# Attention slots of a decoder layer: the router product in another PSUM bank, and the residual add ahead of the choice's piece

**Profiler page.** One profiled execution on the slowest core, in us unless ns is written; L12 is line 12 of the kernel. 1 busy time (PEld: TensorE's weight loads), 2 busy tenths in 40 slices (PEclk: granted clock), 3 DMA queues, 4 the chain that ended last, 5 costly groups with the idle time before them and its releaser, 6 DMA issues.

```text
span 1147.7 us, 15421 instructions
## 1 busy us (share of the span) xinstructions
PE 1090.9 (95%) x5617; PEld 857.7 (75%) x5617; DVE 850.5 (74%) x1208; ACT 681.8 (59%) x1003; POOL 360.8 (31%) x433
## 2 busy tenths in 40 slices
PE   5999999999869999989699999999999999999996
PEld 4999999899758888777567777777777777766664
DVE  6645354364777777667788898988988989888894
ACT  6424132231465655543477787787887877777773
POOL 2323333332441221121324424434434344222221
PEclk8999999999999999999799999999999999999998
DMA  8012030302310222324899999999999999999982
GB/s 246 3 43 68 19 92 2 92 19 83 119 24 20 92 93 93 129 93 168 309 366 368 372 369 376 373 374 376 372 372 378 365 369 358 372 357 364 371 318 62
DMA packets 77403, 253.64 MB, mean 221 GB/s; under 512 B 18832, under 2 KB 43408, under 8 KB 52752
## 3 DMA queue, kind: packets, MB, share of 16 engines
q1 hardware_dynamic: 70160, 235.85, 55.2%
q0 software_dynamic: 7168, 16.79, 6.2%
HBM read 240.03 MB, written 20.97 MB: 227 GB/s over the span
## 4 chain that ended last, share of the span: by engine, by line
PE 74%; DMA 8%; DVE 8%; ACT 4%; issue 3%; POOL 1%; SPq 0%; DVEq 0%; POOLq 0%; ACTq 0%
PE banks L2134 9%; PE banks L2136 9%; PE banks L2135 9%; DMA raw<-in_w_gate 6%; PE banks L2153 4%; PE banks L2157 4%; PE banks L2155 4%; PE banks L1528 4%; PE banks L1541 4%; PE banks L1526 4%; PE banks L1527 4%; PE banks L1543 4%; PE banks L1542 4%; PE banks L2110 2%; PE banks L1670 1%
## 5 line engine op out<-in xcount | busy, mean ns | idle before, releaser
L2054 DVE TENSOR_TENSOR wlo<-raw,whi 128x2048 fp32r<-128x2048 f32 x190 | 427.8, 2286 | 47.7 <-ACT whi L2003 47.6
L2003 ACT CAST whi<-raw 128x2048 fp32r<-128x2048 f32 x188 | 354.0, 1910 | 34.0 <-DMA raw<-in_w_gate 20.5
L1985 POOL DMA_INDIRECT out<-y_sb,table_i x32 | 152.5, 4767 | 195.7 <-ACT y_sb L2021 191.0
L2134 PE MATMUL banks<-whi,rT_hi 128*96 128x512 f32 x512 | 206.3, 403 | 3.6 <-DVE wlo L2054 2.6
L2136 PE MATMUL banks<-whi,rT_lo 128*96 128x512 f32 x512 | 202.5, 395 | 0.0
L2135 PE MATMUL banks<-wlo,rT_hi 128*96 128x512 f32 x512 | 201.4, 393 | 0.0
L2134 PEld LDWEIGHTS banks<-whi,rT_hi 128*96 128x96 f32 x512 | 82.9, 162 | 38.2 <-issue 3.8
L2136 PEld LDWEIGHTS banks<-whi,rT_lo 128*96 128x96 f32 x512 | 82.7, 161 | 36.2
L2135 PEld LDWEIGHTS banks<-wlo,rT_hi 128*96 128x96 f32 x512 | 83.3, 163 | 31.5
L1976 POOL DMA_INDIRECT rows<-xn_rows,table_i x30 | 49.0, 1634 | 179.7 <-PE banks L2110 164.5
L874 ACT ACTIVATE qk_sq<-banks 128x256 f32<-128x256 f32 x32 | 12.3, 385 | 129.1 <-PE banks L1528 129.0
(11 more groups left out here) (250 smaller groups left out, 2068.6 us busy)
## 6 DMA issues: line engine op xcount, KB each, us to landing
raw<-in_w_gate SPq DMA_DIRECT2D x64, 1024.0 KB, 21.8
raw<-in_w_up SPq DMA_DIRECT2D x64, 1024.0 KB, 21.9
raw<-in_w_down SPq DMA_DIRECT2D x64, 1024.0 KB, 23.3
c_raw<-in_w_in SPq DMA_DIRECT2D x12, 512.0 KB, 3.8
q_raw<-in_w_in SPq DMA_DIRECT2D x12, 512.0 KB, 6.6
x_stage<-in_x SPq DMA_DIRECT2D x8, 512.0 KB, 6.5
wo_raw<-in_w_out SPq DMA_DIRECT2D x2, 2048.0 KB, 7.7
h_sb<-in_x SPq DMA_DIRECT2D x8, 512.0 KB, 5.1
```

What stands on the lines that cost most here:

```text
L1985: pool.indirect_dma_start(out=s.out_rows, out_offset=bass.IndirectOffsetOnAxis(ap=s.table_i[:, e:e + 1], axis=0), in_=s.y_sb[e % 2][:], in ...
L2003: act.copy(s.w_hi[i % HI][:], s.raw[i % RING][:]).then_inc(s.hi_ready, 1)
L2054: dve.tensor_tensor(s.w_lo[i % RING][:], s.raw[i % RING][:], s.w_hi[i % HI][:].bitcast(F32), ALU.subtract).then_inc(s.lo_ready, 1)
L2134: pe.matmul(o, s.rT_hi[e % 2][:, c, :], hi[:, c4, :], start=(c == 0), stop=False)
```

**Timings so far.**

| | before |
|---|---|
| median of 3 runs | 1148.7 us (1146.43 to 1149.9) |
| profiled execution | 1149.47 us, span 1147.7 us |
| PE busy | 1090.9 us (95%) |
| DVE busy | 850.5 us (74%) |
| ACT busy | 681.8 us (59%) |
| DMA, mean | 221 GB/s; 366 to 378 GB/s in most of the second half |
| chain that ended last | PE 74%, DMA 8%, DVE 8%, ACT 4%, issue 3% |

**Reference program.**

```python
x = x + jnp.concatenate([attn_o, conv_o], axis=-1) @ w_out[l]     # h
hn2 = rms_norm(x, ffn_norm_gain[l])
# inside hier_moe(hn2, ...):
g_logits = xf @ w_group_router                                     # 4 groups
e_logits = jnp.einsum('nd,gde->nge', xf, w_expert_router)          # 4 x 8 experts
g_sel = argmax(g_logits); top_v, top_i = top_k(e_logits[g_sel], 2)
# every token goes through its 2 experts: (silu(x @ w_gate) * (x @ w_up)) @ w_down
```

**Modification.** For the first six tiles the router product goes to bank 5, columns 128 to 164, which lie between that bank's o row and turned q. With that, two waits of TensorE go: the router product no longer waits for VectorE's low half of the turned o row (`oT_ready`), and the next turn of the maps no longer waits for the copied logits. In VectorE's order each half of the sum of x and the projection (`add_x`) moves from behind the piece of normalising or choosing of its slot (`route_piece`) to in front of it. The last two tiles keep bank 4. No operation is added or taken away.

```diff
+    def routed_at(i):
+        return ps[:, 5 if i < NT - 2 else 4, 128:128 + GROUPS + E]
...
             def copy_logits(i):
-                act.activation(s.logits[:, i % 2, :], ps[:, 4, 128:128 + GROUPS + E], ACT.Identity,
+                act.activation(s.logits[:, i % 2, :], routed_at(i), ACT.Identity,
...
                 if g >= 2:
                     low_oT(g - 2)
+                i, q = fill_at(g)
+                if i is not None and q >= 2:
+                    add_x(i, q - 2)
                 route_piece(g)
...
-                i, q = fill_at(g)
-                if i is not None and q >= 2:
-                    add_x(i, q - 2)
                 if g > 1:
                     low_chunks(g)
...
             def turn_maps(g, part):
-                    i = turn_b_at(g)
-                    if i is not None:
-                        pe.wait_ge(logits_copied, i + 1)
...
             def route_tile(i, g, parts=(0, 1)):
-                if i < NT - 2:
-                    pe.wait_ge(oT_ready, g - 1)
-                else:
+                if i >= NT - 2:
                     pe.wait_ge(mapsA_copied, SLOTS_2)
-                    ins = pe.matmul(ps[:, 4, 128:128 + GROUPS + E], s.hnT[:, c, :], s.w_route[:, c, :], start=(c == 0), stop=(c == KC - 1))
+                    ins = pe.matmul(routed_at(i), s.hnT[:, c, :], s.w_route[:, c, :], start=(c == 0), stop=(c == KC - 1))
```

**Effect.** The kernel now needs 0.54% less time.

The changed kernel takes 1143.74 us (median; 1139.73 to 1146.75) where the kernel before takes 1149.9 us beside it (1146.43 to 1154.1): ratio 0.9946, 95% interval 0.9931 to 0.996, so 6.2 us faster. The profiled execution has a span of 1141.4 us (before: 1147.7).

What follows compares the result with a forecast made beforehand. TensorE was taken to set the pace in the attention slots, so only its idle time could be given back: 2.0 + 0.4 + 1.7 = 4.1 us. About 70%, 2.9 us, gave 1145.8 us, between 1141.5 and 1149.3.

Steps and rivals of the forecast that it cites:

- upper bound of 4.1 us: TensorE's idle time in the attention slots that the change could give back: 2.0 + 0.4 + 1.7 us.
- a change within 0.3%: Outcome for the whole kernel's time, given 0.51; faster by over 0.3% had 0.40, slower by over 0.3% had 0.09.
- The 30% taken off for waits that come back: In the attention slots, some removed idle time turns into other TensorE waits, so about 70% of 4.1 us was taken.
- The wait in front of the router products: TensorE stood 2.0 us over six tiles, 1.9 for the low half of the turned o row; counted as removed.
- The wait of the next turn of the maps for the logits: Behind the router products, TensorE's turn of the maps stands for the copied logits, about 0.4 us; counted as removed.
- The wait of the turn of h for the sum with x: TensorE's turn of h waited 1.7 us; the sum, now ahead of the choice's small operations, should be in time.
- TensorE's clock: Granted clock of 0.93 in the attention slots at 480 us, TensorE busy 36.47 of 40 us; no size given.
- What the slots save reaches the end: Events of the slots' last tiles release the expert weights' stream, so it moves up with them; full saving of 2.9 us.
- The strongest way to the other side: VectorE's later choice pieces delay the next slot's maxima by about 0.75 us in six slots; time near 1152 us.

**Why the prediction was right on the direction and short on the size.**

The main cause of the 6.2 us is the move of the router product to another bank with its waits gone, and not the order of the sum: the move alone took 1141.8 us, ratio 0.9938 (0.9916 to 0.9959), the order alone 1147.4 us, ratio 0.9992 (0.997 to 1.0015). Within the move the traces point to one wait: the router product no longer stands for VectorE's low half of the turned o row. With that wait alone put back into the changed kernel, the five slots that follow the second to the sixth router product went from 3.4 us of gain to 0.2, the clock fell three times again in the late slots, and the first to the last slot took 219.1 us, as before the change (219.4; 211.3 with the change). With the wait for the copied logits put back instead, the gain of those five slots stayed at 3.5 us. The measured times give that wait a smaller share: 1146.6 us with the wait for the o row back and 1144.0 us with the wait for the logits back, 2.6 us apart. Why the first of the two is still faster than the kernel before (0.9964, 0.9946 to 0.9983) is open.

The forecast was 2.9 us faster, to 1145.8 us, 70% of an upper bound of 4.1 us made of three idle times. The measured 1143.7 us lies in its range of 1141.5 to 1149.3 us, but the gain was about twice the forecast and above the bound, and no term of the sum reaches the range's lower part; that the time fell into it is partly luck. The likeliest outcome by the prediction's chances, a change within 0.3% (0.51), did not come; the time fell by 0.54%, to which it gave 0.40. The 30% taken off for waits that come back fits none of the terms: the first came back not at all, the third whole. Term by term:

- The wait in front of the router products, put at 2.0 us: mis-sized. It came from the matmuls' idle column. The weight loads of the same products had stood 3.0 us, and 3.4 us were gained, in each slot 0.01 to 0.07 us more than the weight loads had stood, but for the last slot (0.25 more). The matmuls' idle column hid part of the wait.
- The wait of the next turn of the maps for the logits, put at 0.4 us: it was there and gave nothing. The 0.4 us by "issue" in the matmuls' column still stand in the changed kernel, so they were not that wait. In the weight loads it shows in front of the turns behind the fourth to the sixth product, 0.14, 0.20 and 0.26 us, and it goes with the change; but with it put back, these idle times return and the five slots still gain 3.5 us.
- The wait of the turn of h for the sum with x, put at 1.7 us: this step failed. Moving the sum ahead of the choice's piece moves nothing that comes last: the low half of the convolution (`mc_lo`) still closes VectorE's slot, the next multiply of TensorE needs it, and a wait of 2.1 us for it stood there instead. With the order alone changed the kernel took 1147.38 us, ratio 0.9992 (0.997 to 1.0015). Behind the slots it brought the second expert's gather 0.5 us forward: from the last mix of the maps (VectorE's, one in each slot) to that gather the traces show 34.0 us in all kernels with the new order and 34.5 to 34.7 in those without, and a wait of 0.7 us for the last maps is gone. At the second expert's first product the spread between traces is larger than that: 51.8 to 52.9 us behind the last mix with the new order, 52.4 to 53.7 without.
- TensorE's clock: the prediction named the clock of 0.93 in the stretch from 480 to 520 us and made no term of it. In the traces this was the largest omission. In both traces of the kernel before, the granted clock fell from 1.00 to 0.50 three times between 470 and 525 us, in slots where TensorE waited 0.5 to 1.1 us several times; in the trace of the kernel after it did not, and the four slots where the drops had been were 4.9 us shorter. With idle products put into the waits, and every wait kept, the drops went too and the slots were 4.6 us shorter: about 1.5 us for each drop. That these us are in the measured 6.2 is not shown (below). The Trainium skill, in "TensorE: Matmul & The Clock Gate", section "What's actually happening", says that the lower clock is the default and that activity of the engine releases it; the trace agrees so far as the drops went where the waits were filled.
- "What the slots save reaches the end": only in part. The second expert's products began 8.1 us sooner, and it stayed so up to the 25th, at 17.7 us each in both kernels from the third on; then the weights' stream became the limit in both, at about 18.6 us an expert, and 5.8 us were left at the last expert. Windows of the kernel before,

```profile
575.00:900.00 325.00, 324.53 (x1544) 230.59 (x1543) 290.56 (x190) 255.40 (x204) 124.21 (x37) 1.00 1.01 372
900.00:1100.00 200.00, 197.81 (x935) 138.74 (x934) 173.22 (x110) 151.46 (x122) 65.61 (x21) 1.00 1.00 367
```

and of the kernel after,

```profile
575.00:900.00 325.00, 324.54 (x1545) 230.55 (x1544) 292.31 (x191) 256.45 (x204) 128.33 (x36) 1.00 1.01 371
900.00:1100.00 200.00, 196.59 (x922) 136.86 (x921) 172.76 (x111) 150.98 (x122) 61.35 (x21) 1.00 0.99 367
```

show TensorE almost without a gap up to 900 us and with gaps of 2.2 and 3.4 us in all behind it, at a DMA share of 0.99 to 1.01 throughout. From the second expert's first product to the end the traces of all kernels took 566.7 to 571.8 us, without a link to the slots, so the 1.9 us given back there between these two traces may be chance.

- The strongest way to the other side, that the choice's pieces, now later, hold up the next maxima: no slot became longer by more than 0.2 us.

The sum as the two traces show it, 6.3 us of span: 0.4 us ahead of the slots, in code that no kernel changed; 8.1 us in the slots, of which 3.4 us behind the router products and 4.9 us where the clock's drops were, less 0.3 us in the others; 0.3 us lost from the last mix to the second expert's first product, and 1.9 us given back among the experts.

Open: how much of the clock's share is in the measured medians. The kernel with the filled waits was not clearly faster (ratio 0.999, 0.9967 to 1.0014), although its slots were 4.6 us shorter. Among the executions of the kernel before, those with a mean clock of 0.986 or more have a median of 1147.7 us and those with 0.983 or less 1151.6 us, which fits a cost of some us but does not say where it falls. Between kernels the mean clock over all executions does not go with the time: 0.984 before, 0.987 after, 0.986 with the filled waits and 0.986 with the o row's wait put back, but 0.984 with the router product's move alone, which is as fast as the full change. Open too: the kernel with the o row's wait put back measured 0.9964 (0.9946 to 0.9983), though its trace is as long in the slots as that of before. Its span is 2.7 us shorter, of which 1.6 us lie ahead of the slots in code that no kernel changed; the second trace of the kernel before is 1.7 us shorter there too, so that part is chance.

**What to carry to other kernels.**

Read a wait of TensorE from the idle time of its weight loads as well as of its matmuls, and check it against the distance between two instructions of another engine that each round has once: here one wait was worth all of its weight loads' idle time (3.0 us) and another none of it (0.6 us). Before counting on an operation moved ahead, look at what the same engine does last in that round and who waits for it: an order that leaves the last operation in place moves a wait, not the time. And where a stretch shows a granted clock under 1.00, look for the drops and give them a term of their own; ask whether the stage behind can take the gain, and do not count it before the median shows it.

**What the runs showed that was not expected.**

The granted clock fell to 0.50 in slots whose longest single wait of TensorE was 1.1 us, each time for 3.4 us, at about 1.5 us of lost time. The places shift from execution to execution (477, 505 and 518 us in one trace of the kernel before, 489, 502 and 516 us in the other), and so does the count where some of the waits are left: with only the order of the sum changed, and with only the logits' wait put back, the clock fell once. The waits do not decide it alone. With the logits' wait put back TensorE stood 1.09 us for the mixed maps and 0.89 us for `mc_lo` ahead of its drop at 476 us; the changed kernel stood 1.11 and 0.89 us in the same place and kept the full clock. Each count is from one trace, but for the kernel before, which has two.
